# Hybrid encoder block on 8 cores: the rounded values of six key/value pairs made by ScalarE instead of VectorE

## The diff under test

For pairs 2 to 7 the two `values_high` operations (one per 128-token tile) leave VectorE's list, where they stood between the head sums and the low part of x, and enter ScalarE's list directly behind the square root of the head sums (`head_norm`) and ahead of the rounding of the second x tile. They are a copy from PSUM with a scale per token. Pairs 0, 1 and 8 keep the VectorE form. `values_low` stays on VectorE and waits for the new operation by the same semaphore.

```diff
@@ ScalarE @@
+            def values_high(i):
+                act.wait_ge(rs_done, i + 1)
+                for j, t in enumerate(tiles(i)):
+                    n = TILES.index(t)
+                    last = split_hi(act, value_hi(i, j), value_room(i, j), rs[0:tokens_of(i), n:n + 1])
+                last.then_inc(v_hi_done, 1)
+
...
                 head_norm(i)
+                if i < PAIRS - 1:
+                    values_high(i)
                 if i + 2 < PAIRS:
                     split_x(tiles(i + 2)[1])
@@ VectorE @@
                 key_mults(i)
                 key_sums(i)
-                if i < PAIRS - 1:
-                    values_high(i)
                 if i + 2 < PAIRS:
                     split_x(tiles(i + 2)[0])
```

## The program it belongs to

```python
h = rmsnorm(h_res, norm_mix[l])          # h_res: 16 meta tokens + 2048 tokens, 1024 wide
proj = h @ w_in[l]
q = proj[..., :D_ATTN]                   # 8 heads of 64
k = proj[..., D_ATTN:D_ATTN + D_KV]      # 2 heads of 64
v = proj[..., D_ATTN + D_KV:D_ATTN + 2 * D_KV]
u = proj[..., D_ATTN + 2 * D_KV:]        # input of the pooling mixer
q = apply_axial_rope(rmsnorm(q, q_norm[l]), cos, sin)
k = apply_axial_rope(rmsnorm(k, k_norm[l]), cos, sin)
attn = rmsnorm(gqa_bidirectional(q, k, v), attn_out_norm[l])
pool = rmsnorm(multiscale_pool(u, w_pool[l]), pool_scale[l])
h_res = h_res + jnp.concatenate([attn, pool], axis=-1) @ w_out[l]
# then a SwiGLU feed-forward layer of width 2816 and a final rmsnorm
```

## Where the time went without the edit

| what | value |
|---|---|
| time, median of 3 runs | 431.29 us (430.66 to 431.53) |
| the profiled execution: its time | 431.52 us |
| its span, slowest core (6) | 429.7 us |
| spans of the 8 cores | 427.5 to 429.7 us |
| busy: PE, DVE, ACT, POOL | 96%, 70%, 61%, 42% |
| VectorE `values_high` tile, 128x128 (line 1373) | 329 to 344 ns, 17 of them, from 38.3 to 82.6 us |

### Profiler output for the unedited kernel

One profiled execution on the slowest core, in us unless ns is written; L12 is line 12 of the kernel. 1 busy time (PEld: TensorE's weight loads), 2 busy tenths in 40 slices (PEclk: granted clock), 3 DMA queues, 4 the chain that ended last, 5 costly groups with the idle time before them and its releaser, 6 DMA issues.

```text
span 429.7 us, 7564 instructions; the slowest of 8 cores (427.5 to 429.7 us)
## 1 busy us (share of the span) xinstructions
PE 411.0 (96%) x2932; PEld 376.8 (88%) x2932; DVE 301.2 (70%) x432; ACT 260.4 (61%) x449; POOL 180.3 (42%) x158
## 2 busy tenths in 40 slices
PE   8798999899999999989999999999999999999993
PEld 7677999897777777756999999999999999999993
DVE  3699999786858777669999755555655565555542
ACT  3876677866778787799657544444444444444441
POOL 0388896593868596576433221112111211121101
PEclk9999999999999999999999999999999999999996
DMA  7894999459100000002454655556655565551002
GB/s 207 280 322 141 300 320 317 159 131 309 39 0 2 0 1 2 0 2 84 161 153 170 226 189 195 177 177 190 196 177 177 186 194 186 171 185 51 0 2 98
DMA packets 20596, 63.11 MB, mean 147 GB/s; under 512 B 3024, under 2 KB 3920, under 8 KB 19536
## 3 DMA queue, kind: packets, MB, share of 16 engines
q1 hardware_dynamic: 20128, 62.36, 45.1%
q10 hardware_dynamic: 432, 0.27, 0.2%
HBM read 61.57 MB, written 1.05 MB: 146 GB/s over the span
## 4 chain that ended last, share of the span: by engine, by line
PE 65%; DVE 9%; ACT 8%; DMA 7%; issue 6%; POOL 4%; SPq 0%; DVEq 0%; ACTq 0%; POOLq 0%
PE ps L70 16%; PE ps L71 16%; PE ps L72 16%; DMA x_own<-in_x_own 3%; PE ps L807 3%; PE ps L808 3%; PE ps L777 2%; PE ps L823 2%; DMA ws_raw<-in_x_rest 2%; PE ps L824 2%; PE ps L825 2%; DMA x_tok<-in_x_tok 2%; ACT rounded L65 2%; DVE p_lo L358 1%; PE ps L1001 1%
## 5 line engine op out<-in xcount | busy, mean ns | idle before, releaser
L653 POOL TENSOR_TENSOR silu<-silu,rs 128x256 f32<-128x256 f32 x22 | 31.0, 1409 | 149.4 <-ACT silu L1282 149.4
L358 POOL TENSOR_TENSOR p_lo<-probs,p_hi 128x512 fp32r<-128x512 f32 x32 | 43.5, 1362 | 30.7 <-ACT p_hi L65 30.1
L65 ACT ACTIVATE rounded<-ws_raw 128x1024 fp32r<-128x1024 f32 (+1 forms) x35 | 35.9, 1032 | 33.3 <-PE ps L72 30.1
L1102 ACT ACTIVATE probs<-ps 128x512 f32<-128x512 f32 (+1 forms) x68 | 40.9, 601 | 18.1 <-PE ps L808 17.2
L65 ACT ACTIVATE p_hi<-probs 128x512 fp32r<-128x512 f32 (+1 forms) x68 | 42.4, 630 | 0.0
L70 PE MATMUL ps<-wkv_hi,rounded 128*128 128x256 f32 x128 | 37.0, 289 | 4.8 <-DVE wkv_lo L1317 3.2
L358 DVE TENSOR_TENSOR p_lo<-probs,p_hi 128x512 fp32r<-128x512 f32 x32 | 26.2, 821 | 16.5 <-ACT p_hi L65 16.4
L72 PE MATMUL ps<-wkv_hi,x_lo 128*128 128x256 f32 x128 | 35.8, 280 | 0.0
L71 PE MATMUL ps<-wkv_lo,rounded 128*128 128x256 f32 x128 | 35.7, 279 | 0.0
L65 ACT ACTIVATE k_st<-ws_raw 128x1024 fp32r<-128x1024 f32 x19 | 20.1, 1060 | 24.5 <-PE ps L72 24.5
L1497 DVE TENSOR_TENSOR v_hi<-ws_raw,v_hi 128x1024 fp32r<-128x1024 f32 x18 | 25.0, 1388 | 11.8 <-ACT v_hi L65 11.8
(11 more groups left out here) (307 smaller groups left out, 1532.3 us busy)
## 6 DMA issues: line engine op xcount, KB each, us to landing
ws_raw<-in_w_stream SPq DMA_DIRECT2D x74, 512.0 KB, 3.6
ws_raw<-in_x_rest SPq DMA_DIRECT2D x7, 1024.0 KB, 9.6
x_tok<-in_x_tok SPq DMA_DIRECT2D x12, 512.0 KB, 8.6
qu_raw<-in_w_qu SPq DMA_DIRECT2D x12, 256.0 KB, 8.8
x_own<-in_x_own SPq DMA_DIRECT2D x4, 288.0 KB, 10.6
q_raw<-in_w_kv SPq DMA_DIRECT2D x1, 1024.0 KB, 7.1
ws_raw<-in_w_qu SPq DMA_DIRECT2D x4, 256.0 KB, 14.5
ws_raw<-in_x_tok SPq DMA_DIRECT2D x2, 512.0 KB, 9.5
```

Of the source, the lines that this page charges most:

```text
L65: return act.activation(hi, src, ACT.Copy, scale=scale)
L358: subtract(dst[keys_of, n % RING, :], probs[keys_of, n % P_RING, :], p_hi[keys_of, n % RING, :].bitcast(F32), ALU.subtract).then_inc(pool_ ...
L653: pool.tensor_tensor(silu[:, f % 2, :], silu[:, f % 2, :], rs2[:], ALU.mult).then_inc(scaled_done, 1)
L1102: act.activation(probs[0:r, n % P_RING, :], ps[0:r, 4 + (g + kt) % 2, :], ACT.Exp, scale=SCALE).then_inc(exp_done, 1)
```

## Expected

TensorE was taken to have no gap in the loop, with ScalarE itself the chain behind its last wait. 431.29 us + 0.45 for pair 7's copies + 0.15 for later loads gave 431.9 us, range 430.9 to 432.9 us.

## Timing with the edit

New time over old: 1.0035, so close to no change.

| | kernel before | changed kernel |
|---|---|---|
| median of 7 runs | 430.93 us (430.61 to 431.53) | 432.19 us (431.68 to 433.04) |
| ratio to before | 1 | 1.0035, 95% interval 1.0023 to 1.0047 |
| VectorE busy in the profiled execution | 301.2 us | 297.1 us |
| ScalarE busy | 260.4 us | 262.7 us |

The changed kernel is slower by 0.35%, which is 1.5 us of 430.93 (1.0 to 2.0 by the interval); the two medians differ by 1.26 us. The copies on ScalarE are no dearer than the operations that they replace on VectorE: the pair of them is 0.61 us long in the timeline, and it holds up the next operation by 0.50 us.

What follows compares the result with a forecast made beforehand.

Steps and rivals of the forecast that it cites:

- its term for pair 7: At the loop's end, pair 7's new operations directly behind the root delay the chain to the rounded queries: +0.45 us.
- its term for all the rest: The square of token rows releases their next load, so later loads add 0 to 0.5 us, taken as 0.15 us.
- VectorE's freed time is worth almost nothing: In the loop over pairs TensorE has no gap, so VectorE giving up 0.60 us a pair buys almost nothing.
- two copies cost ScalarE 0.4 to 0.5 us a pair: On ScalarE, 128 elements from PSUM take about 0.25 us; two, partly overlapped, add 0.4 to 0.5 us a pair.
- in the earlier pairs an idle time of ScalarE takes up most of the addition: Before pair 7's chain, ScalarE's idle waits, 1.29 us until a token-row load in the seventh pair, absorb most added time.

## Looking back

### Why the prediction was right in the time and wrong in two steps

The forecast was 431.9 us, 0.6 us above the time before, most likely within 0.2%; measured were 432.19 us beside 430.93 us, +0.35%. The direction was right, the size was less than half of it, and two of the steps did not hold. That 431.9 lies so near to 432.19 is in part luck: the forecast started from 431.29 us, 0.36 us above the median of all runs, its term for pair 7 was 0.45 us where 0.0 was measured, and its term for all the rest 0.15 us where pairs 2 to 5 alone cost 1.2.

- **That VectorE's freed time is worth almost nothing: held.** With VectorE freed alone, and nothing added on ScalarE, the kernel was faster by 0.12% (0.03 to 0.21), 0.5 us for 3.6 us of work taken away.
- **That two copies cost ScalarE 0.4 to 0.5 us a pair: held.** They delay what follows by 0.50 us.
- **That the addition of pair 7, which stands in the chain to the rounded queries, is kept to the end as 0.45 us: not borne out.** With the change for pair 7 alone the time did not move (ratio 1.0001, interval 0.9991 to 1.0011, which is -0.4 to +0.5 us and just reaches the 0.45). Reading the chain of one core as free of slack was the error: that was the core whose token rows came latest. Before the change TensorE waited for the queries on cores 3 and 6 alone; on the other six it went from the last keys to the maximum's matmuls in 0.47 us, and the queries had been ready for 0.1 to 0.7 us. In the changed kernel it waits for them on all eight cores (0.20 to 0.23 us with nothing running), but there ScalarE brings a lag from the earlier pairs along.
- **That in the earlier pairs an idle time of ScalarE takes up most of the addition, so that the sum has no term for it beside 0.15 us for later loads: failed, and this is the term that was mis-sized.** The change for pairs 2 to 5 alone cost 1.2 us (+0.27%, 0.16 to 0.39). The idle 1.29 us was a wait for token rows on one core; on the other seven the longest such wait in the loop was 0.48 us, and three had none. Core 1 has idle times of 1.26 and 1.27 us ahead of the square roots of pairs 4 and 6, but there ScalarE waits for the head sums, and the copies stand behind that wait. In the turn from pair 2 to pair 3 ScalarE has next to nothing to spare: its list is full from 43.88 to 49.42 us of a turn that ends at 49.49 us.

The main cause is the time that the copies take in ScalarE's list, which adds up over the pairs. Two copies a pair of the same size, added alone to the kernel before with VectorE's work untouched, cost 2.2 us (+0.50%, interval 0.36 to 0.63; they read SBUF and hold up ScalarE by 0.59 us a pair, not 0.50), and with the 0.12% that VectorE's freed time gives, this is the measured +0.35% within its interval. The 3.0 us of copies come out as 1.5 us at the end of the stage: on core 1, which no load of token rows holds up for more than 0.22 us, the six turns of the loop took 36.88 us before and 38.40 us after. TensorE pays for it on that core in three waits, and the stretches that end with or hold them grew by 0.54, 0.47 and 0.49 us: for the low part of x ahead of the last pair, for the scaled keys in the middle of it, and for the rounded queries behind it. Behind these, the core took 332.7 us before and 332.4 after.

Why it adds up, as far as it is shown: a turn of the loop has two limits of nearly the same length. One is ScalarE's own list. The other is a ring through three engines: head sums on VectorE, rounding of the second x tile on ScalarE, its low part, the scaling of the keys and the fill on GpSimd, and the next head sums. In the turn from pair 2 to pair 3 the ring takes 5.60 us before (VectorE's own list is full for as long), and ScalarE's list 5.43 us, as the run with VectorE freed shows. The change put 0.50 us of copies into both, and the turn takes 5.96 us. Taking about as much work from ScalarE behind the copies left the ring at 5.97 us, and the time at +0.37%. Moving the copies behind the rounding, and so out of the ring, brought the head sums back to 5.70 us, but left ScalarE's list at 5.93 us, and the time at +0.36%. That the two limits meet is shown for this turn alone, which has 0.36 of the 1.52 us. How the other turns share the rest is not separated; in the next one ScalarE waits for a load of x (1.14 us before, 0.63 us after).

A rival was that VectorE loses by its new order, in which its low part of x runs beside GpSimd's addition of the keys and takes up to 1.65 instead of 1.22 us. The lengthening is there. The Trainium skill, Perfetto Trace Analysis, section Optimizing Scalar/DVE Operations, says that GpSimd and VectorE share a read port of SBUF, and the trace agrees with it (1.65 us beside GpSimd, 1.22 without). But the lengthening was there too, at 1.65 us, in the run with VectorE freed alone, which was faster than the kernel before, so it does not make the loss. Ahead of the last pair it takes 0.4 us of the 0.5 us that the two operations gave up; what is late there is the head sums of pair 6, by 0.99 us on core 1. The same section says that work may be offloaded to ScalarE if VectorE is saturated. VectorE was busy 4.93 of 5.00 us in this loop, and offloading lost 1.5 us: in the turn from pair 2 to pair 3 ScalarE and the ring had no more room than VectorE.

### What to carry to other kernels

A busy share does not say what work may be moved where: count each engine's list over one turn of the loop, and add up every ring of hand-overs that leads back to the same operation of the next turn. An engine at 3.62 of 5.00 us may have its idle time in waits for loads, as here, and next to none in another turn. Where a change is made in every pair, try it in some of them: that pairs 2 to 5 cost 1.2 us and pair 6 or 7 alone 0.1 us or less, each give or take 0.5, shows that the loss comes from the loop and not from its end, which no single wait in the trace shows.

### What the runs showed that was not expected

VectorE's operations on two SBUF tiles take different times with what GpSimd does beside them. The clearest is the addition of the query's turned parts (128x512): 0.68 us where it began just ahead of GpSimd's low part of x, 2.31 us where it began 0.88 us into it (core 1; all eight cores show these lengths within 0.01 us). VectorE's low part of x takes 1.22 us, and 1.65 us where it began 0.16 us into GpSimd's key addition; four query products take 3.36 us before and 3.98 us in the changed kernel. GpSimd's own low part of x is 2.40 us in some turns and 2.93 us in the one where VectorE's addition began just ahead of it. So moving an operation of 0.6 us shifted the length of others by up to 1.6 us, and the trace shows it as a longer operation and not as a wait.
